# Value projections one head pair later, and a pair's outputs inside the next pair, in two attention mixers

### Which function is being tuned?

```python
def second_block(x, mem, positions, ...):
    h = x
    for i in range(DEPTH):                          # DEPTH = 2
        u = rms_norm(h, mix_pre_g[i])
        if kind == 0:                               # layer 0
            y = dilated_attention_mixer(u, a_w_in[j], a_w_out[j], cos, sin)
        elif kind == 1:                             # layer 1
            y = differential_attention_mixer(u, b_w_in[j], b_w_out[j], ...)
        h = h + rms_norm(y, mix_post_g[i])
        ...                                         # memory attention, feed-forward

def dilated_attention_mixer(u, w_in, w_out, cos, sin):
    q, k, v = jnp.split(u @ w_in, 3, axis=-1)       # 16 heads of 64
    q, k = apply_partial_rope(q), apply_partial_rope(k)
    ...                                             # three banded patterns, joined by their softmax sums
    return merge_heads(o) @ w_out

def differential_attention_mixer(u, w_in, w_out, lam_q1, lam_k1, lam_q2, lam_k2, sub_g, cos, sin, layer_idx):
    q, k, v = jnp.split(u @ w_in, 3, axis=-1)       # 8 heads with two 64-wide maps each
    ...
    a = p[:, :, 0] - lam * p[:, :, 1]               # p: softmax of the two score maps
    o = rms_norm(a @ v, sub_g) * (1.0 - lam_init)
    return merge_heads(o) @ w_out
```

### Which lines change?

The order of the units becomes a table: after q, k and v of pair 0 and q and k of pair 1, each round makes q and k of its pair and v of the pair before, and the last v unit is made in the eighth round. `values(r)` (the transposes that turn a v tile) moves from the end of a round to behind the first scores of the next, and for the last pair stays where it was. `outputs` moves from behind a round's first scores to the place ahead of its second scores. Two filler groups of the eighth round go in the dilated mixer (one gives its place to half a unit) and two in the differential one. `norm_spread(0)` and `(1)` move behind the second `turn`. The other engines' orders follow. Rounds one and two make five halves each where they made six; the second half of round one's last unit comes behind the first scores of round two. The eighth round makes two halves where it made none.

```diff
+MIX_ORDER = [(0, 0), (1, 0), (2, 0), (0, 1), (1, 1)]
+MIX_ORDER += [u for r in range(2, 8) for u in ((0, r), (1, r), (2, r - 1))] + [(2, 7)]
...
-        order += [(at + 8 * part + r, 8) for r in range(8) for part in range(3)]
+        order += [(at + 8 * part + r, 8) for part, r in MIX_ORDER]
...
 # TensorE, values(r)
-                    pe.wait_ge(bank_free, first + 3 * r + 3)
-                    pe.wait_ge(f_sin, 2 * (pairs + r + 1) + (1 if r + 1 < PAIRS else 0))
+                    pe.wait_ge(bank_free, first + MIX_ORDER.index((2, r)) + 1)
+                    pe.wait_ge(f_sin, 2 * (pairs + min(r + 2, PAIRS)))
+                    if r == PAIRS - 1:
+                        pe.wait_ge(f_v_ready, pairs + r)
...
 # TensorE, the rounds
                 for r in range(1, PAIRS + 1):
                     more = r < PAIRS
-                    if more:
+                    if r == 1:
                         half(0)
-                    if r == 1:
                         kept_busy(F_O, 6, 2 * P)
+                    elif r > 2 and more:
+                        half(0)
                     score(r - 1, 0)
                     if r >= 2:
+                        values(r - 2)
+                    half(1 if more else 0)
+                    if r >= 2:
                         outputs(r - 2)
-                    if more:
-                        half(1)
                     score(r - 1, 1)
                     turn(r - 1, 0)
-                    if more:
-                        half(0)
-                    else:
-                        kept_busy(W_BANK[0] if diff else F_R, 3, 2 * P)
+                    half(0 if more else 1)
                     score(r - 1, 2)
-                    if not more and diff:
-                        norm_spread(0)
-                        norm_spread(1)
                     turn(r - 1, 1)
                     if more:
                         half(1)
+                    elif diff:
+                        norm_spread(0)
+                        norm_spread(1)
                     else:
+                        pe.wait_ge(f_v_ready, pairs + PAIRS - 1)
                         kept_busy(F_R, 3, 2 * P)
                     score(r - 1, 3)
                     if not more:
@@
                         else:
-                            kept_busy(F_R, 3, 2 * P)
                             out_begun((0, 1))
                     turn(r - 1, 2)
-                    values(r - 1)
                     if more:
                         half(0)
...
+                    else:
+                        values(r - 1)
...
                     turn(r - 1, 3)
-                    if more:
+                    if more and r > 1:
                         half(1)
...
 # VectorE, the rounds (ScalarE's weight splits move in the same way, its values(r - 2) behind exps(r - 1, 0))
-                    if more:
-                        ahead(first + 3 * r + 2)
+                    ahead(first + (5 if r == 1 else 3 * r + 1))
...
                     normalise(r - 1, 0)
+                    if more:
+                        evict(r, 0)
                     if r >= 2:
                         take(r - 2)
-                    if more:
-                        evict(r, 0)
                     maxima(r - 1, 1)
...
                     maxima(r - 1, 2)
+                    if not more:
+                        evict(r - 1, 2)
...
                         rope_sin(r, 1)
-                        ahead(first + 3 * r + 4)
+                        if r > 1:
+                            ahead(first + 3 * r + 3)
                         rope_add(r, 1)
-                        evict(r, 2)
+                        if r > 1:
+                            evict(r - 1, 2)
```

More of the change, by code:

```diff
@@ L1257, in fused @@
                         else:
-                            kept_busy(F_R, 3, 2 * P)
                             out_begun((0, 1))
                     turn(r - 1, 2)
-                    values(r - 1)
                     if more:
                         half(0)
[L1264 to L1269, removed]
-                    else:
-                        out_begun((2, 3))
+                    else:
+                        values(r - 1)
+                        if diff:
+                            pe.wait_ge(f_copied, turns(l, PAIRS) - 2)
+                            kept_busy(F_T[1], 4, 2 * P)
+                            norm_spread(4)
+                            norm_spread(5)
+                            kept_busy(F_T[1], 1, 2 * P)
+                        else:
+                            out_begun((2, 3))
                     if diff and more and r >= 2:
@@ L2024, in fused @@
                     last = r == PAIRS
-                    ahead(first + 3 * r + 2 if not last else first + 3 * r + 1)
+                    ahead(first + (5 if r == 1 else 3 * r + 1))
                     exps(r - 1, 0)
+                    if r >= 2:
+                        values(r - 2)
                     if not last:
-                        ahead(first + 3 * r + 3)
+                        ahead(first + (6 if r == 1 else 3 * r + 2))
                     exps(r - 1, 1)
@@ L2036, in fused @@
                         out_rounded((0, 1))
-                    else:
-                        ahead(first + 3 * r + 4)
+                    elif r > 1:
+                        ahead(first + 3 * r + 3)
                     exps(r - 1, 3)
@@ L2823, in rope_sin @@
                 def rope_sin(r, k):
-                    if k == 1 and r > 0:
-                        dve.wait_ge(f_v_ready, pairs + r)
+                    if k == 0 and r > 1:
+                        dve.wait_ge(f_v_ready, pairs + r - 1)
                     dve.drain()
```

### Where does the old version spend its time?

The page is one execution under the profiler, slowest core; times in us unless marked ns, Lnnn a source line. Parts: engine busy times, 40 slices in busy tenths (PEclk is TensorE's granted clock), DMA queues, the critical chain, the costliest instruction groups (busy, mean ns, idle before and its releaser), DMA issues.

```text
span 3099.4 us, 38484 instructions
## 1 busy us (share of the span) xinstructions
PE 3042.0 (98%) x15248; PEld 2422.4 (78%) x15248; DVE 1754.2 (57%) x2564; ACT 1254.4 (40%) x2084; POOL 297.7 (10%) x257
## 2 busy tenths in 40 slices
PE   7999999999999999999999999999999999999998
PEld 6777888887777888887667878888866678788886
DVE  7755644357656544467775635344577755354444
ACT  6644323245544322344444534232344444342322
POOL 2011100011011100011001102000110010020001
PEclk9999999999999999999999999999999999999999
DMA  3111233332111333332112322233211133223332
GB/s 139 55 49 60 93 100 95 95 96 86 56 42 66 95 96 101 95 95 74 55 55 89 122 68 82 95 98 100 89 60 56 48 95 112 65 89 97 101 95 82
DMA packets 73726, 259.14 MB, mean 84 GB/s; under 512 B 8020, under 2 KB 10200, under 8 KB 73176
## 3 DMA queue, kind: packets, MB, share of 16 engines
q1 hardware_dynamic: 72824, 252.99, 26.1%
q0 software_dynamic: 736, 3.87, 0.4%
HBM read 254.73 MB, written 2.10 MB: 83 GB/s over the span
## 4 chain that ended last, share of the span: by engine, by line
PE 84%; issue 6%; DVE 6%; ACT 1%; POOLq 1%; DVEq 1%; DMA 0%; POOL 0%; ACTq 0%
PE bank L569 68%; PE bank L499 2%; PE bank L1139 1%; POOLq L3081 1%; PE bank L793 1%; DVE w_lo L2194 1%; PE bank L1150 1%; PE bank L1364 1%; PE bank L1343 1%; PE bank L1094 1%; PE bank L1160 1%; PE bank L1164 1%; PE bank L823 0%; PE bank L836 0%; DMA w_raw<-weights 0%
## 5 line engine op out<-in xcount | busy, mean ns | idle before, releaser
L569 PE MATMUL bank<-a_hi,w_hi 128*128 128x512 f32 x2120 | 848.1, 400 | 19.3 <-DVE w_lo L2194 15.1
L569 PE MATMUL bank<-a_hi,w_lo 128*128 128x512 f32 x2120 | 828.6, 391 | 0.0
L569 PE MATMUL bank<-a_lo,w_hi 128*128 128x512 f32 x2120 | 827.4, 390 | 0.0
L2194 DVE TENSOR_TENSOR w_lo<-w_raw,w_hi 128x1024 fp32r<-128x1024 f32 (+1 forms) x474 | 612.2, 1293 | 285.4 <-ACT w_hi L1470 283.7
L1470 ACT ACTIVATE w_hi<-w_raw 128x1024 fp32r<-128x1024 f32 (+1 forms) x474 | 494.8, 1045 | 417.1 <-DMA w_raw<-weights 417.1
L569 PE MATMUL bank<-b_hi,w_hi 128*128 128x512 f32 (+1 forms) x1516 | 572.9, 378 | 2.6 <-DVE w_lo L2194 1.5
L569 PE MATMUL bank<-b_lo,w_hi 128*128 128x512 f32 (+1 forms) x1516 | 564.2, 372 | 0.0
L569 PE MATMUL bank<-b_hi,w_lo 128*128 128x512 f32 (+1 forms) x1516 | 564.0, 372 | 0.0
L569 PEld LDWEIGHTS bank<-a_hi,w_hi 128*128 128x128 f32 x2120 | 399.3, 188 | 120.0 <-issue 21.7
L569 PEld LDWEIGHTS bank<-a_hi,w_lo 128*128 128x128 f32 x2120 | 399.0, 188 | 85.6
L569 PEld LDWEIGHTS bank<-a_lo,w_hi 128*128 128x128 f32 x2120 | 399.6, 189 | 83.2 <-issue 3.8
(11 more groups left out here) (341 smaller groups left out, 3172.5 us busy)
## 6 DMA issues: line engine op xcount, KB each, us to landing
w_raw<-weights SPq DMA_DIRECT2D x458, 512.0 KB, 3.5
w_raw<-weights SPq DMA_DIRECT2D x16, 384.0 KB, 3.0
x<-x SPq DMA_DIRECT2D x8, 256.0 KB, 7.4
mem<-mem POOLq DMA_DIRECT2D x2, 1024.0 KB, 5.3
out<-x SPq DMA_DIRECT2D x8, 256.0 KB, 2.1
mem<-mem SPq DMA_DIRECT2D x1, 1024.0 KB, 12.4
ple<-ple POOLq DMA_DIRECT2D x2, 512.0 KB, 4.0
o<-c_level SPq DMA_DIRECT2D x1, 512.0 KB
```

What stands on the lines that cost most here:

```text
L569: last = mm(bank[unit_bank(u) if at is None else at][:, 0:cols], w[:, u % SLOTS, ks], t[:, k, 0:cols], start=(k == begun and n == 0), stop ...
L2194: tt(w_lo[:, u % SLOTS, w], w_raw[:, u % SLOTS, w], f32(w_hi[:, u % SLOTS, w]), ALU.subtract).then_inc(w_lo_ready, 1)
```

### How fast was the old version?

| what | before |
|---|---|
| time, median of 3 runs | 3103.43 us (3101.84 to 3103.62) |
| the profiled execution's own time | 3101.19 us |
| its span | 3099.4 us |
| TensorE matmul busy | 3042.0 us (98%) |
| VectorE busy | 1754.2 us (57%) |
| ScalarE busy | 1254.4 us (40%) |
| GpSimd busy | 297.7 us (10%) |
| mean granted TensorE clock | 0.996 |

### What was predicted before the run?

TensorE was taken to bound both mixers, with short waits for VectorE in the differential one. Lost 1.8 + 2.4 + 1.9 + 0.8 = 6.9 us, saved 2.9 us: 4 us longer, 3107.5 us, range 3102.5 to 3111.5 us.

### What happened to the run time?

Change in run time: +0.18%.

| what | before | changed |
|---|---|---|
| time, median of 22 runs each | 3103.62 us (3101.54 to 3110.32) | 3109.35 us (3107.21 to 3113.71) |
| ratio, 95% interval | 1 | 1.0018 (1.0013 to 1.0024) |
| the profiled execution's own time, its span | 3101.19, 3099.4 us | 3109.94, 3108.1 us |
| TensorE matmul busy | 3042.0 us | 3042.9 us |
| VectorE, ScalarE, GpSimd busy | 1754.2, 1254.4, 297.7 us | 1753.7, 1254.9, 299.3 us |

The kernel is 5.7 us slower (3109.35 - 3103.62). The busy times of all engines are the same within 2 us and no useful work was added, so the loss must be waiting, or work that runs slower.

A forecast was written before the change was run, and what follows sets the result against it.

The forecast's parts named there:

- The other outcome: Both mixers: rope ready in time for round two and last rounds keep all their savings; kernel ends at about 3100 us.
- The waits for the rope: Ahead of round two's first scores, TensorE waits for GpSimd's product and an addition: 1.8 us dilated, 2.4 us differential, lost.
- What stopping does to the clock: TensorE's work behind its stops: the prediction's sum has no term for a lower clock.
- The wait ahead of the fourth transposes: Differential mixer's rounds: with values moved away, 0.44 us lost once and some 0.25 us six times, 1.9 us together.
- The other waits: Last round's first scores, with rope close ahead, and first outputs, waiting for fresh values: perhaps 0.8 us lost.
- The last rounds' savings: Last rounds: half a unit replaces a 1.46 us filler; saves 1.4 us dilated, 2.7 less 1.2 us differential.
- The filler behind the dilated mixer's fourth scores: Dilated mixer's last round: it covered a wait for VectorE's low parts, so its removal gives nothing.

### Why the kernel is slower, and where the prediction stands

The main cause is an empty place in TensorE's order. Rounds one and two of each mixer make five halves instead of six (a half is 12 matmuls of a projection, 2.75 us), and the missing work leaves the end of round one with nothing to do while GpSimd and VectorE finish the rope that round two's first scores need. TensorE stood still for 1.71 us in the dilated and 2.24 us in the differential mixer, and in the second of these its granted clock fell to 0.50, the lower of its two levels, for at least 6.5 us, so that the stretch from round two's first to its second scores took 10.47 us instead of 7.84 us. That is 1.71 + 2.24 + 2.63 = 6.6 us, more than the whole change of 5.7 us between the medians; other small waits and the savings of the last rounds nearly cancel. Two runs show it: with 1.9 us of filler in the differential mixer's empty place the clock stayed at 1.00 and the differential mixer took 2.6 us less; with half a unit made there again in both mixers, the two took 4.5 us less and the kernel 3105.4 us, ratio 1.0007 of the kernel before (0.9998 to 1.0016).

- **The forecast of 3107.5 us, 4 us slower, has the right sign; 3109.35 us was measured, inside the range of 3102.5 to 3111.5 us.** That it lies inside owes something to the range's width: without the slow clock's 2.6 us the loss between the two traces is some 3.8 us, near the 4 us forecast, and no term of the sum stood for those 2.6 us. The other outcome that it named, about 3100 us if the rope is ready in time, did not come: the rope was late in both mixers.
- **The waits for the rope** were forecast at 1.8 and 2.4 us and measured at 1.71 and 2.24 us. This step was right: the price was the end of GpSimd's product plus an addition, less the end of TensorE's last transposes.
- **What stopping does to the clock** was left out of the sum without a reason, and this is the step that failed: 2.6 us. The forecast took the rows' durations as they were, from stretches at clock 1.00, and carried them over into an order in which TensorE stops. The engine had waited 0.93 us, done 0.66 us of transposes and stood still for another 1.1 us when the clock went to its lower level. The Trainium skill, "TensorE: Matmul & The Clock Gate", sections "What's actually happening" and "Loop structure matters more than you think", names two levels, 1.2 and 2.4 GHz, and says that a long wait for a DMA between matmuls lets the clock drop to the lower one. The trace agrees, here with waits for other engines: the granted clock was 0.50, and the scores took 2.08 us there and 1.13 us elsewhere.
- **The wait ahead of the fourth transposes** in the differential mixer, from in front of which the 0.44 us of values were taken, was forecast at 0.44 us once and 0.25 us in six rounds; measured were 0.45 us and about 0.2 us a round (28.43 us for 28.22 us). With the transposes moved 1.4 us later the round was 28.23 us again, so this was the cause.
- **The other waits**, 0.8 us for the last round's rope and for the values that the first outputs need, were forecast too high: from round two's to round eight's second scores the dilated mixer lost 0.1 us in all, and the differential mixer's last first scores waited 0.46 us, against 0.31 us before.
- **The last rounds' savings**, from half a unit in the place of a filler, were forecast at 1.4 us in the dilated mixer and 1.5 us in the differential one. In the dilated mixer 1.4 us came between the second and fourth scores, and in the differential one 1.8 us, of which 0.7 us went behind the last scores; the late eviction holds up the spread norms there by 1.47 us of waiting, and the fourth scores come no sooner for it. So the savings were 2.5 us for 2.9 us forecast. The filler behind the dilated mixer's fourth scores was forecast to give nothing when it went, and it gave nothing: the wait for VectorE's low parts ahead of the output products grew from 0.64 us to 2.13 us.
- **Moving the outputs** behind the half unit cost nothing that the traces show in the steady rounds: the dilated mixer's rounds took 28.83 us (28.88 us before). It wasn't tried alone.

With the half unit made at the end of round one again and the fourth transposes 1.4 us later, what is left of the change came out at 3104.4 us, ratio 1.0002 (0.9993 to 1.0011): no difference that these runs can resolve, against the kernel before. Whether the order could be made faster than before by spreading the missing halves differently was not tried.

### What carries over to other kernels?

Moving work from the full part of a pipelined loop to its poorly filled tail pays only the filler that it replaces; look at once at the place that it comes from, and ask there which dependency the moved work was covering. Price a new wait on TensorE with more than its length: work that follows may run at the lower clock. Here 1.9 us of filler in a wait of 2.24 us took 2.6 us off the mixer, though the rope came no sooner; the other mixer's 1.71 us cost only themselves, so read the granted clock behind each wait. Before taking a short instruction out from in front of a waiting one, read how much time the waiting one has to spare.

### What was not expected of the hardware?

TensorE's granted clock fell 1.1 us into a stop of 2.24 us that came 0.66 us after another of 0.93 us, and stayed low for at least 6.5 us, which cost 2.6 us. In a stop of 1.71 us in the same place of the other mixer, with no wait shortly before it, it stayed at 1.00, and so it did where 1.9 us of filler shortened the 2.24 us to 0.51 us. So the length of the one stop doesn't decide it alone; whether the earlier stop had a part in it, these runs don't show. Nor does the clock fall only at a stop: in the first stack of the kernel before, behind 16 matmuls of 2 columns and 32 of 64 with no wait that the timeline shows, it was 0.50 from 843 to 845 us, and products took 0.63 us instead of 0.39 us.
